# Running the projection and the attention of a decoder layer in one block, with every crossing wait written out

## The edit

One block for the first two stages.

`project` and `attend` no longer open blocks: each returns or builds five functions, one for each engine, and a new `run_both` runs the two in one block, an engine's part of `project` ahead of its part of `attend`. Semaphores of both stages now live to the end. `crossed` is a list of waits for all of `project`'s last signals; each engine calls it ahead of its first write to reused memory. TensorE does not call it: it waits for single banks in `banks_left`, and the first two conv products swap banks (3 before 2). ScalarE makes the high halves of `attend`'s slabs ahead of `crossed`, GpSimd two of the low halves (slabs 11 and 12), which stood behind its memsets of constants. The tail of waits of the SyncE program is gone from `project`.

```diff
+        def crossed(engine):
+
+            engine.wait_ge(projected, len(OUTS))
+            engine.wait_ge(conv.scaled, EARLY_CONV)
+            engine.wait_ge(conv.step, conv.STEPS)
+            engine.wait_ge(rows_ready, 1)
+            engine.wait_ge(slabs.hi_ready, KV_SLABS + AHEAD)
+            engine.wait_ge(slabs.split, KV_SLABS + AHEAD)
+            engine.wait_ge(rows_stored, DMA)
+            engine.wait_ge(ones_stored, DMA)
+            for n in range(2):
+                engine.wait_ge(k_stored[n], DMA * (KEY_TILES + KT))
+                engine.wait_ge(v_stored[n], DMA * T // 2)
+
+        def banks_left(pe, bank):
+
+            if bank == 3:
+                pe.wait_ge(bank_free, KV_OUT + KT)
+            else:
+                pe.wait_ge(conv.scaled, EARLY_CONV)
+                pe.wait_ge(rows_ready, 1)
...
-    CONV_BANKS = (2, 3, 4, 5, 2, 4, 6)
+    CONV_BANKS = (3, 2, 4, 5, 2, 4, 6)
...
+            crossed(sp)
             load_keys(0)
             load_keys(1)
...
+            for n in own_slabs[:2]:
+                slabs.low(pool, KV_SLABS + n)
+            crossed(pool)
+            pool.wait_ge(slabs.split, KV_SLABS + own_slabs[2])
             g.memset(q_b[SHIFT:ROWS, :, :].bitcast(F32), 1.0)
             g.memset(q_c[SHIFT:ROWS, :, :].bitcast(F32), 1.0).then_inc(ones_set, 1)
...
-            for n in own_slabs[:-len(SLAB_SLOTS)]:
+            for n in own_slabs[2:-len(SLAB_SLOTS)]:
                 slabs.low(pool, KV_SLABS + n)
...
             for n in range(CONV_ALONE):
+                banks_left(pe, CONV_BANKS[n])
                 for c in range(C):
                     conv_piece(n, c)
...
             for n in own_slabs[:-len(SLAB_SLOTS)]:
                 slabs.high(act, KV_SLABS + n)
 
+            crossed(act)
             nc.scalar.activation(sums[:, 0:1], k["eps"][:, :], ACT.Exp).then_inc(sums_placed, 2)
...
                 mix_conv(n)
             scaled = CONV_ALONE
             dve.wait_ge(shift_zeroed, 1)
+            crossed(dve)
...
+def run_both(nc, before, parts):
+
+    with ExitStack() as ctx:
+        ctx.enter_context(nc.allow_non_contiguous_dma(reason="small vectors and rows of a head"))
+        block = ctx.enter_context(nc.Block())
+
+        @block.sync
+        def _(sp):
+            before[0](sp)
+            parts[0](sp)
+
+        @block.gpsimd
+        def _(pool):
+            before[1](pool)
+            parts[1](pool)
...
```

More of the change, by code:

```diff
@@ L64, with __init__ @@
 class Memory:
-    def __init__(self, nc, ctx):
-        self.nc, self.ctx = nc, ctx
+    def __init__(self, nc, ctx, sem_ctx=None):
+        self.nc, self.ctx, self.sem_ctx = nc, ctx, sem_ctx or ctx
     def sb(self, name, shape, dt=F32):
@@ L73, in sem @@
     def sem(self, name):
-        return self.ctx.enter_context(self.nc.semaphore(name))
+        return self.sem_ctx.enter_context(self.nc.semaphore(name))
     def sems(self, name, n):
@@ L269, with project @@
 NO = {key: n for n, key in enumerate(OUTS)}
-def project(nc, k, a, d, psum, slabs, conv):
+def project(nc, outer, k, a, d, psum, slabs, conv):
     with ExitStack() as ctx:
-        m = Memory(nc, ctx)
+        m = Memory(nc, ctx, outer)
         slabs.k_lo = m.sb("wk_lo", [P, KT * C * P], F32R)
@@ L340, in project @@
         own_copied = m.sem("own_copied")
-        ctx.enter_context(nc.allow_non_contiguous_dma(reason="small vectors, a channel per partition"))
-        block = ctx.enter_context(nc.Block())
         KEY_TILES = KT * CHUNKS
@@ L381, in value_low, with sync_part @@
             return eng.tensor_tensor(lo, raw, hi.bitcast(F32), ALU.subtract)
-        @block.sync
-        def _(sp):
+        def sync_part(sp):
             def load_x(j, piece):
@@ L451, in _, with gpsimd_part @@
                 slabs.load(sp, KV_SLABS + n)
[L453 to L460, removed]
+        def gpsimd_part(pool):
             g = nc.gpsimd
@@ L497, in _, with tensor_part @@
                 slabs.low(pool, KV_SLABS + n)
-        @block.tensor
-        def _(pe):
+        def tensor_part(pe):
             def sum_squares(j):
@@ L577, in _, with scalar_part @@
                     end.then_inc(rows_turned, 1)
-        @block.scalar
-        def _(act):
+        def scalar_part(act):
             def x_high(j, c):
@@ L669, in _, with vector_part @@
                 slabs.high(act, KV_SLABS + n)
-        @block.vector
-        def _(dve):
+        def vector_part(dve):
             v = nc.vector
@@ L810, in _, with attend @@
                     v.tensor_copy(x_raw[:, 0, :], psum[:, 6, :]).then_inc(rows_ready, 1)
-def attend(nc, k, a, d, psum, slabs, conv):
+        def crossed(engine):
[16 more added lines that the diff above has]
+                pe.wait_ge(rows_ready, 1)
+        parts = (sync_part, gpsimd_part, tensor_part, scalar_part, vector_part)
+        return parts, crossed, banks_left
+def attend(nc, outer, k, a, d, psum, slabs, conv, before, crossed, banks_left):
     PAIR = 2
@@ L929, in attend @@
         mix_hi_ready = m.sem("mix_conv_hi_ready")
-        ctx.enter_context(nc.allow_non_contiguous_dma(reason="rows of a head"))
-        block = ctx.enter_context(nc.Block())
         first_ps = psum[:, 0:PAIR, 0:Q]
@@ L1005, in _, with gpsimd_part @@
                 load_values(h)
-        @block.gpsimd
-        def _(pool):
+        def gpsimd_part(pool):
             g = nc.gpsimd
@@ L1350, in _ @@
                     divide(h // 2 - 1, DIVIDE_SLOTS.index(g))
+        parts = (sync_part, gpsimd_part, tensor_part, scalar_part, vector_part)
+        run_both(nc, before, parts)
+def run_both(nc, before, parts):
[10 more added lines that the diff above has]
+            parts[1](pool)
+        @block.tensor
+        def _(pe):
+            before[2](pe)
+            parts[2](pe)
+        @block.scalar
+        def _(act):
+            before[3](act)
+            parts[3](act)
+        @block.vector
+        def _(dve):
+            before[4](dve)
+            parts[4](dve)
 def mix_and_feed(nc, k, a, out, psum, slabs):
@@ L1821, in build @@
         conv = Conv(nc, m, k)
-        project(nc, k, a, d, psum, slabs, conv)
+        before, crossed, banks_left = project(nc, ctx, k, a, d, psum, slabs, conv)
         k |= {"num": m.sb("num", [P, 2, Q]), "den": m.sb("den", [P, 2, Q]), "rden": m.sb("rden", [P, Q]),
               "y_sq": m.sb("y_sq", [P, Q])}
-        attend(nc, k, a, d, psum, slabs, conv)
+        attend(nc, ctx, k, a, d, psum, slabs, conv, before, crossed, banks_left)
         mix_and_feed(nc, k, a, out, psum, slabs)
```

## The program it belongs to

```python
h = rmsnorm(x, g_mix[l])
z = h @ w_in[l]                      # 1024 columns in, 3 * 512 conv + 3 * 512 attention + 8 gates out
gb, gc, xc = z[..., :o1], z[..., o1:o2], z[..., o2:o3]
q, k, v, f_logit = ...               # 8 heads of 64
y_conv = gb * causal_dwconv(gc * xc, w_conv[l])
log_f = jax.nn.log_sigmoid((f_logit + b_f[l]).astype(jnp.float32))
y_attn = fox_attention(q, k, v, log_f)
mix = jnp.concatenate([rmsnorm(y_conv, g_conv_out[l]), rmsnorm(y_attn, g_attn_out[l])], axis=-1)
x = x + mix @ w_o[l]
h = rmsnorm(x, g_ffn[l])
u = causal_dwconv(h @ w_up[l], w_ffn_conv[l])
a, g = u[..., :D_FF], u[..., D_FF:]
x = x + (jax.nn.silu(g) * a) @ w_down[l]
return rmsnorm(x, g_final)
```

## Baseline

| what | value |
|---|---|
| device time, median of 3 | 601.88 us (599.06 to 602.57) |
| device time of the profiled execution | 598.93 us |
| span of its slowest core (all: 588.8 to 597.2) | 597.2 us |
| TensorE busy | 571.3 us (96%) |
| VectorE busy | 364.2 us (61%) |
| ScalarE busy | 307.7 us (52%) |
| GpSimd busy | 269.6 us (45%) |
| TensorE idle at the meeting of the two stages | 1.77 us |

### One profiled run, no edit

How to read it: one execution, slowest core, us unless ns; L and a number is a source line. 1 busy time by engine, 2 the same in 40 slices (tenths; PEclk the granted TensorE clock), 3 DMA queues, 4 the chain that set the end, 5 groups by cost and what they waited for, 6 DMA issues and landing times. The chain is left out here.

```text
span 597.2 us, 10959 instructions; the slowest of 8 cores (588.8 to 597.2 us)
## 1 busy us (share of the span) xinstructions
PE 571.3 (96%) x4254; PEld 545.2 (91%) x4254; DVE 364.2 (61%) x599; ACT 307.7 (52%) x498; POOL 269.6 (45%) x165
## 2 busy tenths in 40 slices
PE   7999999999999987989979999999999999999995
PEld 6899899899998987988878999999999999999995
DVE  2885665365625655787887986587545455554553
ACT  4827144045142533077947688586555454545432
POOL 5341030030006977257535463788654655565401
PEclk9999999999999999999979999999999999999996
DMA  8575432532746798989968980583945554564001
GB/s 233 196 209 178 177 142 106 176 128 120 212 177 169 188 230 181 227 276 198 202 157 185 235 229 2 172 302 120 343 163 178 212 184 146 202 212 142 1 1 71
DMA packets 50684, 104.23 MB, mean 175 GB/s; under 512 B 5388, under 2 KB 25516, under 8 KB 50476
## 3 DMA queue, kind: packets, MB, share of 16 engines
q1 hardware_dynamic: 50344, 103.26, 58.3%
q10 hardware_dynamic: 288, 0.27, 0.1%
HBM read 84.32 MB, written 19.19 MB: 173 GB/s over the span
## 5 line engine op out<-in xcount | busy, mean ns | idle before, releaser
L206 POOL TENSOR_TENSOR w_lo<-w_raw,w_hi 128x1024 fp32r<-128x1024 f32 (+1 forms) x69 | 167.5, 2439 | 138.9 <-ACT w_hi L199 121.9
L199 ACT ACTIVATE w_hi<-w_raw 128x1024 fp32r<-128x1024 f32 (+1 forms) x72 | 75.5, 1057 | 56.6 <-PE psum L86 49.0
L84 PE MATMUL psum<-h_hi,w_hi 128*128 128x258 f32 x352 | 100.1, 284 | 0.0
L86 PE MATMUL psum<-h_hi,w_lo 128*128 128x258 f32 x352 | 99.7, 283 | 0.0
L85 PE MATMUL psum<-h_lo,w_hi 128*128 128x258 f32 x352 | 99.3, 282 | 0.0
L1050 POOL TENSOR_TENSOR p_lo<-p_sb,p_hi 128x516 fp32r<-128x516 f32 x37 | 49.1, 1333 | 55.3 <-ACT p_hi L1191 54.9
L84 PE MATMUL psum<-w_hi,x_hi 128*128 128x260 f32 x256 | 72.8, 284 | 0.0
L86 PE MATMUL psum<-w_hi,x_lo 128*128 128x260 f32 x256 | 72.4, 283 | 0.0
L85 PE MATMUL psum<-w_lo,x_hi 128*128 128x260 f32 x256 | 72.2, 282 | 0.0
L85 PEld LDWEIGHTS psum<-h_lo,w_hi 128*128 128x128 f32 x352 | 66.9, 190 | 0.0
L84 PEld LDWEIGHTS psum<-h_hi,w_hi 128*128 128x128 f32 x352 | 66.7, 189 | 0.0
(11 more groups left out here) (200 smaller groups left out, 1557.6 us busy)
## 6 DMA issues: line engine op xcount, KB each, us to landing
w_raw<-in_w_up SPq DMA_DIRECT2D x44, 512.0 KB, 5.3
dn_raw<-in_w_down SPq DMA_DIRECT2D x22, 512.0 KB, 3.8
v_d<-v_st SPq DMA_DIRECT2D x16, 512.0 KB, 2.9
w_raw<-in_w_own SPq DMA_DIRECT2D x16, 512.0 KB, 7.6
v_h<-v_d SPq DMA_DIRECT2D x8, 1024.0 KB, 9.7
x_raw<-in_x_chunks SPq DMA_DIRECT2D x15, 512.0 KB, 7.7
k_hi_d<-k_hi SPq DMA_DIRECT2D x16, 256.0 KB, 2.6
k_lo_d<-k_lo SPq DMA_DIRECT2D x16, 256.0 KB, 3.3
```

The lines of the kernel that those rows point to most:

```text
L84: nc.tensor.matmul(out, l_hi, r_hi, start=start and n == 0, stop=False)
L86: last = nc.tensor.matmul(out, l_lo, r_hi, start=False, stop=stop and n == len(parts) - 1)
L199: self.nc.scalar.activation(hi, raw, ACT.Copy).then_inc(self.hi_ready, 1)
L206: self.nc.gpsimd.tensor_tensor(lo, raw, hi.bitcast(F32), ALU.subtract).then_inc(self.split, 1)
```

## Timing with the edit

About level: a run takes 0.46% more time than it did.

The changed kernel takes 603.27 us in the median against 601.53 us for the kernel before. The ratio of their comparable executions is 1.0046, with a 95% interval of 1.0026 to 1.0066: some 2.8 us. The profiled execution took 601.95 us, with cores from 593.0 to 600.2 us.

The account below looks back on a forecast made before the run. It took TensorE to bound the kernel, busy for 571.3 of 597.2 us. The terms summed to 0.5 us less to 1.5 us more on 601.9, giving 602.4 us in a range of 598.6 to 605.6 us.

Parts of the forecast that it names:

- TensorE's early start brings little: At the former meeting: first late conv product starts 1.77 us earlier, only lengthening the wait for keys; some 0.3 us remain.
- VectorE stretches under the splits: End of projection: VectorE's steps and scalings end at 224 to 227 us, not 222.2; bank and key loads 2 to 4.5 later.
- The first score: Start of attention: first score comes 1.5 to 3.5 us later, a quieter DMA queue giving back a little.
- The counter-weight: Under the running maximum: fewer splits lie there, so up to the 2.0 us of its longest wait come back.
- The sum: Whole kernel, all terms together: 0.5 us less to 1.5 us more on 601.9; 602.4 us predicted.
- the likeliest case: Key loads delayed by VectorE's stretched steps, partly offset under the running maximum: 0.5 us less to 1.5 us more.
- The strongest way to the other side: End of projection: VectorE slips steps between splits, keys load on time, 2 and 0.3 us come back: 599.5 us; no chance given.

## Looking back

### Why the prediction was right in its cause and short in its size

**The main cause.** The kernel is slower because two more slab splits on GpSimd, moved ahead of its constants, stretch VectorE's last steps of the projection, and the keys' loads and a bank of TensorE wait for these steps. With only these two splits put back behind the constants, one block and all written-out waits kept, the kernel took 0.9985 of the time of the kernel before (0.9958 to 1.0013), against 1.0046 (1.0026 to 1.0066) with them ahead. With the splits moved into the projection of the old two-block kernel alone, TensorE idled 5.4 to 7.9 us at the meeting instead of 1.5 to 3.4, and the profiled execution took 602.06 us, beside a median of 599.41 us for the kernel before.

**TensorE's early start brings little: right.** It was said that the 1.77 us at the meeting would turn into a longer wait for the keys, with some 0.3 us left. With the splits put back the first late conv product starts at once, the keys are waited for 2.4 to 3.7 us instead of 0 to 1.9, and the time does not change beyond its interval.

**VectorE stretches under the splits: right.** It was said that its steps and scalings end at 224 to 227 us instead of 222.2, with the second conv product's bank and the keys' loads 2 to 4.5 us later. On the core that was read they ended at 226.84 us and the load went out 4.4 us later; counted from the last matmul of the projection, the loads are 3.8 us later in the mean of eight cores, and the bank is waited for 2.5 to 4.0 us. The five steps read and write SBUF alone, and on that core four of them took 2.4 to 2.5 us each, one per GpSimd split; the scalings, which read PSUM, took 0.41 to 0.43 us under the same splits. The Trainium skill, page "SBUF — State Buffer", section "SBUF: two separate sides", says that an operation of VectorE with two SBUF inputs or in a two-port mode and one of GpSimd that reads SBUF exclude each other for the whole instruction; the trace agrees, 2.45 us against 0.43 us for the same product.

**The first score: right.** It was to come 1.5 to 3.5 us later, with a little given back by a quieter queue. It came 3.2 us later in the mean of eight cores, and the time from the first key load to it fell from 7.4 to 6.8 us; that the queue is what shortened it is not shown.

**The counter-weight: right.** Up to 2.0 us were to come back under the running maximum. Every score is made twice, first for this maximum and then for use. From the first score to the first used one the eight cores took 23.0 us before and 20.9 us after, 2.1 us less.

**The sum: mis-sized, because it ended too early.** From 0.5 us less to 1.5 us more was forecast for the likeliest case. At the first used score that was so: 1.0 us more in the mean of eight cores. But the sum took nothing behind that point, without a reason, and the time rose by 2.8 us. In the profiled executions the stretch from there to the end grew from 340.5 to 343.1 us in the mean. Two things are met in it.

The first is late keys. SyncE issues all loads of the attention in one order, so what follows late key loads is late as well: on one core the loads of `w_o` begin at 247.01 us instead of 243.87. Four of eight cores of the changed kernel wait 0.5 to 1.1 us for the keys of the fourth or fifth head near 274 or 290 us, 0.4 us in the mean of eight cores, and none of the kernel before waits there.

The second is a collision near 300 us: a VectorE product beside a GpSimd split takes 4.2 us or 0.64. Where it takes 4.2, TensorE waits 3.7 us, and on the core that was read its granted clock falls to 0.50 in the following 5 us. Cores that met it took 343.9 us (before) and 345.5 us (after) from the first used score to the end, the others 339.4 and 340.8. It hit two of eight cores before and four after, and the slowest core sets the time. Two more cores with some 4.7 us each are an estimated 1.2 us in the mean of eight. That the change makes it more frequent is not shown: one execution of each kernel was profiled, and on fifteen of the sixteen cores the product starts 0.47 to 0.52 us ahead of the split, whether it then takes 4.2 us (six cores) or 0.64 (nine).

With the 0.4 us of the keys that leaves about 1 us of the 2.6 without a place, and how the loss behind the first used score divides stays open. With VectorE's divisions moved by a slot, all cores of both kernels met a wait of 2.6 to 3.5 us there; the changed kernel was then slower by 1.9 us in the mean over cores and executions, but in the profiled executions by only 1.1, with 0.9 up to the first used score and 348.1 us in both kernels behind it.

**The strongest way to the other side,** that VectorE slips its steps in between the splits, happened half: as a rule it slips in one step at each boundary. With five steps that is four or five splits, not none.

**The delay up to the first used score runs through VectorE's order.** With the last two scalings put ahead of the five convolution steps and the crossing no longer waiting for the steps, the splits still ahead, the stretch from the last matmul of the projection to the first used score was 30.6 us, against 34.0 in the changed kernel and 32.9 before. Yet the kernel took 1.0007 of the time before (0.9978 to 1.0035): six of eight cores then waited 1.8 to 3.8 us for the keys of the fourth head, and four met the collision near 300 us. I had expected 0.993 to 0.998, with the same mistake as in the prediction: a gain was counted at the first used score and not followed to the next load.

### What to carry to other kernels

Before moving work of GpSimd forward to fill an idle stretch, look at which short VectorE steps on SBUF run there and what waits behind them: each may cost the length of one GpSimd instruction. Here that was 2.4 us, and five steps of some 0.4 us each took up to 11.4 us. Replacing a meeting of all engines by single waits gained nothing clear of noise here (0.9985, 0.9958 to 1.0013), as the last of these waits is the one that the meeting waited for. Put what releases the loads ahead of what doesn't: that made the stretch up to the first used score 3.4 us shorter. Follow a delay of a load queue to the loads behind it, and count at the end of the stage, not at its first product.

### What was not expected of the hardware

- Back-to-back GpSimd instructions leave VectorE one step per boundary as a rule, but not at each. In the kernel before, a product of the convolution let a boundary between two splits pass and took 4.06 us; in the changed kernel it took 6.43 us on one core. Near 300 us a product of the divisions took 4.2 or 0.64 us, though on fifteen of sixteen cores it started within the same 0.05 us ahead of the split.
- A wait of 3.7 us costs more than itself. On cores that met it the wait was some 2.8 us longer than on the others (3.7 against 0.9, on one core 0.1), but the stretch from the first used score to the end 4.5 us longer before and 4.7 after. Windows of core 1 of the changed kernel; the columns are the stretch, its length, busy time (and instructions) of TensorE, its weight loads, VectorE, ScalarE and GpSimd, the granted clock, the DMA share and GB/s:

```profile
300.00:305.00 5.00, 1.28 (x10) 1.07 (x9) 5.00 (x3) 1.47 (x3) 3.96 (x3) 0.94 0.84 164
305.00:310.00 5.00, 5.00 (x24) 4.71 (x25) 2.93 (x7) 1.12 (x2) 0.00 (x0) 0.50 0.67 147
310.00:315.00 5.00, 5.00 (x38) 4.87 (x37) 4.17 (x8) 4.32 (x9) 1.29 (x1) 0.88 0.75 206
```

In the 5 us after the wait TensorE is always busy but gets 24 matmuls done at a granted clock of 0.50, the 1.2 GHz level; before it, from 295 to 300 us at full clock, it did 42.
